# Output product, routing norm and routing logits of a block in one loop, with the mixer's rows kept in SBUF

**Trace summary.** One profiled execution on the slowest core, in us unless ns is written; L12 is line 12 of the kernel. 1 busy time (PEld: TensorE's weight loads), 2 busy tenths in 40 slices (PEclk: granted clock), 3 DMA queues, 4 the chain that ended last, 5 costly groups with the idle time before them and its releaser, 6 DMA issues. The chain is left out here.

```text
span 3216.3 us, 34728 instructions
## 1 busy us (share of the span) xinstructions
PE 2867.0 (89%) x14126; PEld 1571.0 (49%) x14126; DVE 1257.7 (39%) x1827; ACT 848.7 (26%) x1325; POOL 236.0 (7%) x371
## 2 busy tenths in 40 slices
PE   7899999798988899999798977997975999998868
PEld 4575855355544676865355534433443344433333
DVE  1253527467522253436467514894024000000034
ACT  1411214355422412223355411434011011010022
POOL 0000000001110000000001110700000000000020
PEclk9999999899999999999899997998976999999979
DMA  3111110101113011110101123133245999999871
GB/s 124 28 25 36 29 32 14 66 1 66 40 53 103 25 27 34 34 33 7 66 1 66 40 74 92 40 124 150 99 165 198 397 376 395 399 398 390 324 266 66
DMA packets 203295, 394.08 MB, mean 123 GB/s; under 512 B 11648, under 2 KB 84096, under 8 KB 202880
## 3 DMA queue, kind: packets, MB, share of 16 engines
q1 hardware_dynamic: 189312, 341.51, 29.9%
q0 software_dynamic: 6912, 25.17, 2.0%
q10 hardware_dynamic: 6912, 25.17, 1.9%
HBM read 337.29 MB, written 54.53 MB: 122 GB/s over the span
## 5 line engine op out<-in xcount | busy, mean ns | idle before, releaser
L2117 PE MATMUL ex_p<-ex_w,ex_xT 128*32 128x512 f32 (+2 forms) x1696 | 339.6, 602 | 17.7 <-DMA ex_w<-in_w 16.5
L545 PE MATMUL v_gs_b<-v_hT,v_gs_w 128*128 128x512 f32 x512 | 228.0, 602 | 3.7 <-ACT v_gs_f L686 3.7
L545 PE MATMUL u_gs_b<-u_hT,u_gs_w 128*128 128x512 f32 x512 | 227.1, 600 | 3.0 <-ACT u_gs_f L686 3.0
L2117 PEld LDWEIGHTS ex_p<-ex_w,ex_xT 128*32 128x32 f32 (+2 forms) x1696 | 121.6, 133 | 218.9 <-issue 216.9
L1441 PE MATMUL mx_p<-hT,mx_w 128*128 128x512 f32 x512 | 222.7, 597 | 6.2 <-DMA mx_w<-in_w_in 6.2
L2140 PE MATMUL ex_py<-ex_w,ex_hT 128*32 128x512 f32 (+2 forms) x848 | 169.5, 594 | 0.8 <-ACT ex_hT L2176 0.8
L1441 PEld LDWEIGHTS mx_p<-hT,mx_w 128*128 128x128 f32 x512 | 98.1, 192 | 130.1 <-issue 123.4
L2192 DVE TENSOR_TENSOR ex_h<-ex_p,ex_s 128x512 f32<-128x512 f32 x24 | 16.6, 691 | 365.9 <-ACT ex_s L2170 365.9
L545 PEld LDWEIGHTS v_gs_b<-v_hT,v_gs_w 128*128 128x128 f32 x512 | 96.8, 192 | 121.3 <-issue 114.5
L545 PEld LDWEIGHTS u_gs_b<-u_hT,u_gs_w 128*128 128x128 f32 x512 | 96.5, 191 | 120.5 <-issue 113.7
L321 PE MATMUL b_op_ps<-b_op_w,b_op_y 128*128 128x512 f32 x256 | 111.9, 600 | 18.2 <-DMA b_op_w<-in_w_out 18.2
(11 more groups left out here) (471 smaller groups left out, 4269.8 us busy)
## 6 DMA issues: line engine op xcount, KB each, us to landing
ex_w<-in_w SPq DMA_DIRECT2D x192, 1024.0 KB, 16.0
u_gs_w<-in_w_in SPq DMA_DIRECT2D x24, 512.0 KB, 4.0
v_gs_w<-in_w_in SPq DMA_DIRECT2D x24, 512.0 KB, 4.0
slot_results<-ex_y ACTq DMA_DIRECT2D x24, 512.0 KB, 6.6
mx_w<-in_w_in SPq DMA_DIRECT2D x16, 512.0 KB, 3.8
slot_results<-zero_row SPq DMA_DIRECT2D x1, 8192.0 KB, 24.7
u_lf_x<-in_x SPq DMA_DIRECT2D x8, 512.0 KB, 6.1
u_da_wqk<-in_x SPq DMA_DIRECT2D x8, 512.0 KB, 4.1
```

The lines of the kernel that those rows point to most:

```text
L545: last = nc.tensor.matmul(out[0:w, :], wt[:, n % SCAN_RING, k, 0:w], half(hT[:, k], f), start=(k == 0), stop=(k == KT - 1))
L2117: last = nc.tensor.matmul(ps[c:c + width, :], xT[:, b % 2, k, c:c + width], w13(n, j, k), start=(k == 0), stop=(k == KT - 1))
```

**Old kernel.**

- time, median of 3 runs: 3218.16 us (3211.16 to 3218.83)
- profiled execution: 3218.08 us, span 3216.3 us
- TensorE busy (matmul): 2867.0 us, 89%
- VectorE / ScalarE / GpSimd busy: 1257.7 / 848.7 / 236.0 us
- granted TensorE clock, mean: 0.954
- DMA over the span: 394.08 MB, mean 123 GB/s

**Reference program.**

```python
def second_block(x, p, ...):
    h = _rmsnorm(x, g_mix)
    z = h @ w_in
    conv_v, conv_g, lru_x, lru_g = jnp.split(z, [512, 1024, 1536], axis=-1)
    y_conv = _conformer_conv(conv_v, conv_g, ...)
    xr = _causal_depthwise_conv(lru_x, lru_conv_w, lru_conv_b)
    y_lru = _rglru(xr, ...) * jax.nn.gelu(lru_g)
    x = x + jnp.concatenate([y_conv, y_lru], axis=-1) @ w_out
    hf = _rmsnorm(x, g_ffn).reshape(B * S, D)
    eid, gate = _hier_route(hf, w_group, b_group, w_expert, b_expert)   # top 1 of 4 groups, top 2 of 8 experts
    x = x + _routed_experts(hf, eid, gate, w1, w3, w2)   # (silu(h@w1[e]) * (h@w3[e])) @ w2[e], gated
    e = _rmsnorm(p @ w_ple, g_ple_proj)                  # the embedding
    pg = jax.nn.sigmoid(_rmsnorm(x, g_ple) @ w_ple_gate)
    x = x + pg * e
    return _rmsnorm(x, g_final)
```

**Modification.**

- `out_project` is gone. `mixer` leaves y in SBUF, in one arena that later is also the experts' ring, and loads `w_out` into parts of it that are no longer used. ScalarE does the convolution's Silu before the last two evacuations of the gate.
- `norm_route` becomes `project_route`: per tile, output product, sum, norm, transpose and logits in one loop. Transposes and logits run one and two tiles behind the product. The embedding's input is transposed in this loop; its products stand in the routing chain, between the products of the chain. ScalarE scales the embedding, GpSimd multiplies it by the gain, and ScalarE's queue stores it.
- The loads of the ring's second half wait for the embedding's stores too.
- The experts' weights are read with 8 neighbouring rows (4 for `w2`) on one partition, so that a load takes 8 KB in a row for each partition. To match, the normalised x and the hidden rows are written in a strided order (`by_part`).

```diff
-out_project(nc, S_early, y_mix, d["w_out_2"]..., tile_of(x_dram), tile_of(x3), None, minus_half, "b_")
...
 # mixer, sync
-                for j in tiles:
-                    y_lru.wait(sp, ("l", j))
-                    sp.dma_start(y_dram[CT + j], gl[:, j, :]).then_inc(s_y, 16)
-                for j in tiles:
-                    y_conv.wait(sp, ("c", j))
-                    sp.dma_start(y_dram[j], cb[:, j, :]).then_inc(s_y, 16)
-                sp.wait_ge(s_y, 16 * 2 * CT)
+                conv_done.all(sp)
+                sp.wait_ge(s_prod, CONV_W)
+                lconv.all(sp)
+                for q in range(2):
+                    part = slice(q * KT // 2 * D, (q + 1) * KT // 2 * D)
+                    sp.dma_start(w_out[:, part].rearrange("p (k n) -> p k n", n=D),
+                                 w_out_dram[:, q * KT // 2:(q + 1) * KT // 2]).then_inc(s_wo, 16)
+                sp.wait_ge(s_wo, 32)
 # mixer, scalar
-                for j in tiles[1:]:
-                    evacuate("l" + str(j))
+                evacuate("l1")
                 for j in tiles:
                     act.wait_ge(s_nrm, j + 1)
                     nc.scalar.activation(cb[:, j], cb[:, j], ACT.Silu, ...)
+                evacuate("l2")
+                evacuate("l3")
...
+def by_part(ap, parts):
+    return ap.rearrange("p (c k) -> p k c", k=parts)
...
 # project_route, sync
         load_x(0)
+        load_x(1)
         for to, at in ((gain, R2_FFN), (bias, R2_B), (proj_gain, R2_PROJ)):
             sp.dma_start(to, rows_dram[...].broadcast_to(...)).then_inc(s_rows, 16)
-        load_x(1)
+        load_x(2)
+        sp.dma_start(pt_[:], p_dram.rearrange("(t p) n -> p t n", p=P)).then_inc(s_pe, 16)
         sp.dma_start(wr[:], wr_dram).then_inc(s_w, 16)
-        sp.dma_start(pt_[:], p_dram.rearrange("(t p) n -> p t n", p=P)).then_inc(s_pe, 16)
         sp.dma_start(wp[:], w_ple).then_inc(s_wp, 16)
+        for t in range(TT):
+            sp.wait_ge(s_x3, t + 1)
+            sp.dma_start(x3_dram[t * P:(t + 1) * P, :], xt[:, t % NX, :]).then_inc(s_xo[t % NX], 16)
+            if t + NX < TT:
+                sp.wait_ge(s_xo[t % NX], 16 * (t // NX + 1))
+                sp.wait_ge(s_sq, t + 1)
+                sp.wait_ge(s_n, t + 1)
+                load_x(t + NX)
...
 # project_route, scalar, behind the loop
+        for t in range(TT):
+            act.wait_ge(s_e, t + 1)
+            nc.scalar.activation(sqe[:], p_e(t), ACT.Square, accum_out=sse[:, t:t + 1]).then_inc(s_esq, 1)
+            act.wait_ge(s_ers, t + 1)
+            nc.scalar.activation(em_[:, t % 2, :], p_e(t), ACT.Copy, scale=rse[:, t:t + 1]).then_inc(s_esc, 1)
+            if t:
+                embed_store(t - 1)
...
 # project_route, gpsimd, behind the loop
+        for t in range(TT):
+            pool.wait_ge(s_esq, t + 1)
+            rsqrt_of_mean(nc, c, rse[:, t:t + 1], sse[:, t:t + 1], D, K[:, P:P + 1]).then_inc(s_ers, 1)
+            pool.wait_ge(s_esc, t + 1)
+            nc.gpsimd.tensor_tensor(em_[:, t % 2, :], em_[:, t % 2, :], proj_gain, ALU.mult).then_inc(s_em, 1)
+            if t == GATHER_AT:
+                gather(0)
+                gather(1)
+    GATHER_AT = 5
+
+    def product(pe, t):
+        if t:
+            pe.wait_ge(s_x3, t)
+        for k in range(KT):
+            for f in range(2):
+                last = nc.tensor.matmul(p_op[:, f * HALF:(f + 1) * HALF], y_of(k)[:, t * P:(t + 1) * P],
+                                        w_out[:, k, f * HALF:(f + 1) * HALF], start=(k == 0), stop=(k == KT - 1))
+        last.then_inc(s_op, 1)
...
 # project_route, tensor
         for t in range(TT):
-            pe.wait_ge(s_n, t + 1)
...
-            embed_turn(pe, t)
-            if t:
-                logits(pe, t - 1)
-                embed(pe, t - 1)
-        logits(pe, TT - 1)
-        embed(pe, TT - 1)
+            embed_turn(pe, t)
+            product(pe, t)
+            if t:
+                turn(pe, t - 1)
+            if t >= 2:
+                logits(pe, t - 2)
+        turn(pe, TT - 1)
+        logits(pe, TT - 2)
+        logits(pe, TT - 1)
+        pe.wait_ge(s_x3, TT)
+        embed(pe, 0)
+        embed(pe, 1)
         pe.wait_ge(s_M, 1)
...
         last.then_inc(s_cnt, 1)
+        embed(pe, 2)
         pe.wait_ge(s_cmp, 1)
...
+        embed(pe, 3)
+        embed(pe, 4)
+        embed(pe, 5)
         pe.wait_ge(s_lists, 1)
...
         last.then_inc(s_listed, 1)
+        embed(pe, 6)
+        embed(pe, 7)
+        pe.wait_ge(s_esc, 6)
...
 # project_route, vector, in the loop
+            nc.vector.tensor_tensor(xt[:, t % NX, :], p_op[:], xt[:, t % NX, :], ALU.add).then_inc(s_x3, 1)
...
-            nc.vector.scalar_tensor_tensor(xn[:, t % 2, :], xt[:, t % 2, :], rstd[:, t:t + 1],
-                                           gain, ALU.mult, ALU.mult).then_inc(s_n, 1)
+            nc.vector.scalar_tensor_tensor(xn[:, t % 2, :].rearrange("p (k c) -> p k c", c=P), by_part(xt[:, t % NX, :], KT),
+                                           rstd[:, t:t + 1], by_part(gain, KT), ALU.mult, ALU.mult).then_inc(s_n, 1)
...
 # experts, sync
                     if i == FREE:
                         sp.wait_ge(s_idx, 1)
                         for t in range(2):
                             sp.wait_ge(s_st[t], 16 * TT // 2)
+                            sp.wait_ge(route.embeds_stored[t], 16 * TT // 2)
...
-                    sp.dma_start(to, (w1, w3, w2)[j](ids[n])[:, p * nk:(p + 1) * nk, :]).then_inc(s_ring[i % NR], 16)
+                    part = slice(p * PLACE, (p + 1) * PLACE)
+                    sp.dma_start(ring[:, i % NR, :], (w1, w3, w2)[j](ids[n])[:, part]).then_inc(s_ring[i % NR], 16)
 # experts, vector
-                    nc.vector.tensor_tensor(hid[:], p_3[:], sil[:], ALU.mult).then_inc(h_mul, 1)
+                    nc.vector.tensor_tensor(hid[:].rearrange("p (k c) -> p k c", k=FT), by_part(p_3[:], FT), by_part(sil[:], FT),
+                                            ALU.mult).then_inc(h_mul, 1)
 # second_block
-        one = lambda w, e, split: w[bass.ds(e, 1)].rearrange("o (k p) n -> p (o k) n", p=P)
+        one = lambda w, e: w[bass.ds(e, 1)].rearrange("o (p k) n -> p (o k n)", p=P)
```

More of the change, by code:

```diff
@@ L1296, with mixer @@
     0, 128, 256, 384, 416, 420, 452, 468, 476, 477, 478, 479, 607, 735, 863, 991, 991 + N_SLOTS // P + 1)
-def mixer(nc, S, w_dram, wr_dram, hT, y_dram, K2, cols, clear_extra):
+def mixer(nc, S, arena, w_dram, wr_dram, w_out_dram, hT, K2, cols, clear_extra):
     column = dict(v=0, g=D_CONV, x=2 * D_CONV, l=3 * D_CONV)
@@ L1317, in mixer, with take @@
         sb = lambda name, shape, dt=F32: ctx.enter_context(nc.sbuf_tensor(name, shape, dt))
[L1318 to L1323, removed]
-        th, prod = scratch, scratch[:, 0:3]
[L1325 to L1330, removed]
+        taken = [0]
+        def take(*shape):
+            n = math.prod(shape)
+            flat = arena[:, taken[0]:taken[0] + n]
+            taken[0] += n
+            if len(shape) == 1:
+                return flat
+            if len(shape) == 2:
+                return flat.rearrange("p (a b) -> p a b", b=shape[1])
+            return flat.rearrange("p (a b c) -> p a b c", b=shape[1], c=shape[2])
+        ub = take(CT, PAD + SEQ)
+        xb = take(CT, LRU_W - 1 + SEQ)
+        cb, gl = take(CT, SEQ), take(CT, SEQ)
+        wt = take(4, KT * P).rearrange("p a (k n) -> p a k n", n=P)
+        wri = take(2, CT, P)
+        sg = take(2, HALF)
+        scratch = take(4, SEQ)
+        th, prod = scratch, scratch[:, 0:3]
+        xr = take(CT, SEQ)
+        sd = take(SEQ)
+        ra, ia = take(CT, SEQ), take(CT, SEQ)
+        w_out = arena[:, 0:KT * D]
         sp_ = sb("mx_sp", [P, 6, CT])
@@ L1342, in mixer @@
         s_mu, s_cen, s_sq, s_var, s_sd, s_nrm = (S("mx_mu"), S("mx_cen"), S("mx_sq"), S("mx_var"), S("mx_sd"), S("mx_nrm"))
-        s_y = S("mx_y")
-        y_conv, y_lru = Signal(S("mx_yc"), [("c", j) for j in tiles]), Signal(S("mx_yl"), [("l", j) for j in tiles])
+        y_conv, y_lru, s_wo = S("mx_yc"), S("mx_yl"), S("mx_wo")
         lconv, xr_ready = Signal(S("mx_lc"), tiles), Signal(S("mx_xr"), tiles)
@@ L1702, in norm_route @@
     rse = sb("nr_rse", [P, TT])
-    s_pe, s_wp, s_et, s_er, s_e, s_esq, s_ers, s_em = (S("nr_pe"), S("nr_wp"), S("nr_et"), S("nr_er"), S("nr_e"),
-        S("nr_esq"), S("nr_ers"), S("nr_em"))
+    s_pe, s_wp, s_et, s_ec, s_e, s_esq, s_ers, s_esc, s_em = (S("nr_pe"), S("nr_wp"), S("nr_et"), S("nr_ec"), S("nr_e"),
+        S("nr_esq"), S("nr_ers"), S("nr_esc"), S("nr_em"))
     s_eo = [S("nr_eo0"), S("nr_eo1")]
-    ps, p_e, pl, pt = banks
-    s_x = [S("nr_x0"), S("nr_x1")]
+    p_op, ps, pl, pt = banks
+    p_e = lambda t: pt[:].rearrange("p a n -> p (a n)") if t == TT - 1 else ps[:].rearrange("p k c -> p (k c)") if t % 2 else p_op[:]
+    s_x, s_xo = [S(f"nr_x{i}") for i in range(NX)], [S(f"nr_xo{i}") for i in range(NX)]
+    s_op, s_x3 = S("nr_op"), S("nr_x3")
```

(142 more changed lines are left out.)

160 lines of the change are left out of this document (82 added, 78 removed).

**Effect.** The kernel now needs 1.7% less time.

The changed kernel takes 3162.62 us (median of 4 runs, 3161.73 to 3166.05) against 3218.49 us before: ratio 0.9831, 95% interval 0.9813 to 0.985, 55.9 us less. The two profiled executions differ by 52.0 us in their spans (3216.3 and 3164.3), and the traces are read with that figure.

A forecast was written before the change was run, and what follows sets the result against it. The prediction took one serial path as the bound: mixer, output product, routing norm, routing, experts. It summed 52 - 8 + 10 = 54 us saved, giving 3164 us, range 3132 to 3186.

The forecast's parts named there:

- 52 us less in the loop: From first output product to last logits: norm, transposes and logits run beside the products, so last logits come 52 us earlier.
- an unchanged routing chain: From last logits to first expert product: stays near 50.7 us, the embedding products fitting in its waits.
- a pause of the weight loads: Experts' stage: the ring's second half waits for all embedding stores, so weight loads pause; about 8 us lost.
- their longer rows: Experts' weight loads: rows grow to 8 KB, which may give time back; credited 10 us.
- 17.5 us a tile and 8 us of tail: Output-product loop: TensorE needs 14.0 us for product, about 3.5 for transposes and logits per tile; last logits at 2387.
- The start should hardly move: First output product: mixer ends about 8 us earlier, but the first embedding transpose waits for loads; start at about 2239.
- the strongest way to be slower: Experts' weights: new layout loads 10% slower, about 57 us, ending at 3231 us; chance of slower 0.04.

**Why the prediction was right, and where its terms were not.**

The prediction said 3164 us by 52 us less in the loop, an unchanged routing chain, 8 us lost to a pause of the weight loads and 10 us won by their longer rows; measured are 3162.62 us. That the time came out within 2 us is partly luck: the stretch to the last logits gained 4.9 us more than forecast, the chain lost 9.6 us that were not forecast, and the experts' stage gained 4.6 us where 2 were.

**The main cause** is that sum, norm, transposes and logits now run beside the output products. Before, 112 us of products and the norm loop stood one behind the other, 200.5 us from the first product to the last logits; after it is 143.6 us, 56.9 us less, and the times differ by 55.9 us. With the lag taken out, so that each tile's transposes and logits follow its own product, the kernel took 3246.01 us, and the whole loss, 82.5 us, lies in this stretch: without the overlap the one loop took 226.1 us, longer than the two loops, although it too had no reload of the sum. What the vanished store and reload are worth by themselves (22 us lay between the last output product and the first logits product before) no run separates. The prediction counted 17.5 us a tile and 8 us of tail; a tile took 16.6 us and the tail about 11, so the last logits came 4.6 us earlier than it said.

**Where the embedding's products stand is worth nothing by itself.** With them put back into the loop the kernel took 3162.18 us. In the loop they cost 17.0 us more; in the routing chain they cost 10.9 us there and 5.0 us in the experts' stage, whose weight loads wait for the embedding's stores. So of the 56.9 us, 39.9 come from the one loop with the embedding still in it, and 17.0 from its move, of which 15.9 are given back.

**The step that failed: "the routing chain should stay near that length, the embedding products fitting in its waits".** It grew from 50.7 to 60.3 us. TensorE's products do fit in its waits; what does not fit is the embedding's work on ScalarE and GpSimd. The lists' product and the first expert product on TensorE, first of the kernel before, then of the changed one, divide the chain in two:

```profile
2471.20 7.05 PE L1865 MATMUL ex_p<-ex_w,ex_y 128*128 128x40 f32 x32 [13.17 <-DVE ex_y L1984]
2489.69 16.39 PE L2117 MATMUL ex_p<-ex_w,ex_xT 128*32 128x512 f32 x128 [1.11 <-ACT ex_xT L2162]
```

```profile
2416.07 6.54 PE L1820 MATMUL ex_p<-arena,ex_y 128*128 128x40 f32 x32 [4.47 <-DVE ex_y L1937]
2442.73 16.23 PE L2081 MATMUL ex_p<-arena,ex_xT 128*32 128x512 f32 x128 [6.42 <-ACT ex_xT L2128]
```

From the start of the lists' product on it took 18.5 us before and 26.7 after: the first gather and the copy of the first pass's rows stand behind embedding tiles in the program order of GpSimd and ScalarE. Up to the lists' product it took 32.2 us before (with two of the embedding's scalings, 1.28 us each, on VectorE), 33.7 after, and 29.6 with the embedding put back into the loop. The 4.1 us between the last two are VectorE standing still beside GpSimd's gain products: seven small operations took 3.59 us around one of them, and 1.55 us, as in the kernel before, with the embedding in the loop (VectorE and GpSimd of the changed kernel, then VectorE with the embedding in the loop). Two more such places add 1.6 and 0.8 us.

```profile
2400.17 3.59 DVE L1912 SCALAR_TENSOR_TENSOR nr_nb<-nr_keyr,nr_nb 128x32 f32<-128x32 f32 x7
2400.46 2.34 POOL L1730 TENSOR_TENSOR arena<-arena 128x1024 f32<-128x1024 f32 x1 [1.23 <-ACT arena L1712]
2411.58 1.55 DVE L1909 SCALAR_TENSOR_TENSOR nr_nb<-nr_keyr,nr_nb 128x32 f32<-128x32 f32 x7
```

Four store buffers in place of two took away all of ScalarE's 20.0 us of waits for stores and changed nothing (3163.8 us, chain 60.4): 1.9 us were won behind the lists and lost ahead of them, where one more GpSimd product now met VectorE's chain (0.89 us became 3.04). With the copy of the first pass's rows also moved ahead of the last two embedding tiles, the part behind the lists was 18.7 us again and the chain 54.6, but the kernel took 3169.09 us: the last embedding store came later, and the second pass waited 12.11 us for weights. The first pass and the weights' second half hang on the same two tiles; shortening one alone only moves the wait.

**"The start should hardly move"** was right: 2238.5 and 2238.8 us. Keeping the mixer's rows in SBUF saves a store and a load, but the first product then waits 17.25 us for the embedding's input, which TensorE transposes first. With that one transpose placed behind the first product the kernel took 3144.12 us, 18.5 us less by the medians. The traces show some 16 us of it at this place: the first product starts 3.28 us after the mixer's last instead of 17.7, and the loop, at full clock from the start, is 1.8 us shorter. The change gave them to a new wait.

**The weight loads: two terms with the right signs.** The longer rows were credited 10 us; undoing them cost 7.9 us by the medians and 13 by the ratios to the kernel before, 6.8 us in the trace's experts' stage. The pause was charged 8 us; with the old rows the stage of the changed kernel is 543.5 us against 541.3 before, about 2 us more, and with the embedding back in the loop, where the loads do not wait for its stores, the stage is 5.0 us shorter. Loads were not the one limit of the stage (DMA busy 0.95 of the window before): a pass takes 22.2 us with TensorE busy throughout, and a load rate 5% higher (418 for 398 GB/s) shortened the stage by about 1%. What slower loads would cost, as in the strongest way to be slower (10%, 57 us), no run shows, and the 1% does not bound it: with the old rows the DMA engines were busy all the time too (share 1.03 at 393 GB/s, beside 480.51 of 500 us of TensorE), so loads and products were both near their limit.

**What to carry to other kernels.**

Two loops over the same tiles, one paced by TensorE and one by a chain across engines, are worth fusing if the chain runs a tile or two behind; the same fusion in strict order was slower than the two loops. Work moved into the waits of a chain must be followed to its last piece, and on every engine that it uses: a product on GpSimd held up the chain's VectorE operations here. What stands behind the chain's end in program order delays the next stage, and buffers that it frees late delay the next loads. When a reload is taken away, look at which wait is now first in the program order of the engine that should start.

**What was not expected of the hardware.**

With gaps of 5.5 and 1.3 us in each tile, where transposes and logits follow their own product, the granted TensorE clock averaged 0.79 in the loop, between its levels of 1.2 and 2.4 GHz, and 1.00 without gaps; a third of the loss in strict order (4.2 of 11.5 us a tile) is that.

VectorE can stand still while GpSimd works, as the rows of the routing chain above show; a single operation shows it best. In the changed kernel a VectorE operation on 16 columns took 2.08 us, ending with a GpSimd product of two SBUF tiles that had started just before it:

```profile
2417.44 2.08 DVE L1943 TENSOR_SCALAR nr_ob<-nr_ob 128x16 f32<-128x16 f32 x1
```

```profile
2417.13 2.35 POOL L1730 TENSOR_TENSOR arena<-arena 128x1024 f32<-128x1024 f32 x1 [5.34 <-ACT arena L1712]
```

With four store buffers GpSimd's product starts after it, and the same operation takes 0.18 us:

```profile
2416.34 0.18 DVE L1944 TENSOR_SCALAR nr_ob<-nr_ob 128x16 f32<-128x16 f32 x1
```

The Trainium skill, "SBUF — State Buffer", section "Who interferes with whom", says that GpSimd shares one pair of ports with VectorE, that a tensor_scalar can, in a two-port mode, take that pair, and that in such a case whoever issues first holds it for its whole instruction. These three rows agree.

Strided float32 operands cost VectorE time: the norm with a step of 8 elements took 2.08 us instead of 1.28, the hidden product with a step of 4, one input in PSUM, 1.12 instead of 0.69. TensorE waited for each of them only once: 2.92 us for the last tile's norm (2.15 in the old order) and 0.96 us for the first hidden product (0.59).
